# Eighteen taps of a depthwise convolution move from TensorE to VectorE, beside the attention's first heads

### Which function is being tuned?

```python
for l in range(DEPTH):                      # DEPTH = 2
    z = rms_norm(x, norm_mix[l]) @ w_in[l]
    (q_a, k_a, v_a, q_h, i_h, f_fw, f_bw, g_h, a_c, g_c) = split(z)
    o_att = block_attention(rope(rms_norm(q_a)), rope(rms_norm(k_a)), v_a)   # 8 heads, 2 for keys
    o_hg = hgrn2_bidirectional(q_h, i_h, f_fw, f_bw, g_h, ...)
    o_cv = conformer_conv(a_c, g_c, ...)
    x = x + concatenate([o_att, o_hg, o_cv]) @ w_out[l]
    h = rms_norm(x, norm_mlp[l])
    x = x + square(relu(h @ w_mlp_in[l])) @ w_mlp_out[l]

def conformer_conv(a, gate, w_dw, b_dw, ln_g, ln_b):
    u = a * sigmoid(gate)                            # 256 tokens x 256 channels
    y = depthwise_conv(u, w_dw, padding=15)          # 31 taps per channel
    return silu(layer_norm(y + b_dw, ln_g, ln_b))
```

### Which lines change?

The last 18 taps of the second channel tile are computed by VectorE, 3 after each of the first two parts of the rotary embedding, and 6 in each of the first two turns of other work in the attention, into W. The bias is put in with the first of them, and the sum is added when the tile leaves PSUM. ScalarE makes 44 diagonals instead of 62 per layer.

```diff
-TAPS_AT = [6, 6, 8, 6] + [9] * 4
+TAPS_AT = [4, 4, 4, 6, 7, 7, 6, 6]
+PE_TAPS = sum(TAPS_AT)
+DVE_TAPS_AT = [3, 3, 6, 6]
...
+                conv = [PE_TAPS - CONV_K]
+
+                def conv_taps(k):
+
+                    for i in range(conv[0], conv[0] + DVE_TAPS_AT[k]):
+                        u = UP[:, 1, i:i + TOK]
+                        if i == PE_TAPS - CONV_K:
+                            v.step(dve.tensor_scalar(W[:, 256:512], u, par(l, "cw", CONV_K + i), par(l, "cb", 1), ALU.mult, ALU.add))
+                        else:
+                            v.step(dve.scalar_tensor_tensor(out=W[:, 256:512], in0=u, scalar=par(l, "cw", CONV_K + i), in1=W[:, 256:512],
+                                                            op0=ALU.mult, op1=ALU.add))
+                    conv[0] += DVE_TAPS_AT[k]
...
                     v.step(dve.tensor_tensor(QK[:, 2 * j:2 * j + n, :], M[2][:, 0:256 * n].rearrange("p (a t) -> p a t", t=TOK),
                                              cst("sin").unsqueeze(1).to_broadcast([P, n, TOK]), ALU.mult), sem("rot_read"))
+                    if j < 2:
+                        conv_taps(j)
...
                 def other_outputs(n):
 
+                    if n < 2:
+                        conv_taps(2 + n)
                     if n == 1:
...
                     elif n == 2:
-                        dve.wait_ge(sem("diag_used"), 2 * CONV_K * (l + 1))
-                        for ct in range(2):
-                            c = slice(256 * ct, 256 * ct + 256)
-                            v.step(dve.tensor_scalar(AC[:, c], PS[1][:, c], par(l, "cb", ct), None, ALU.add), sem("cy0_ready"))
+                        dve.wait_ge(sem("diag_used"), PE_TAPS * (l + 1))
+                        v.mark(dve.tensor_scalar(AC[:, 0:256], PS[1][:, 0:256], par(l, "cb", 0), None, ALU.add), sem("cy0_ready"))
+                        v.step(dve.tensor_tensor(AC[:, 256:512], PS[1][:, 256:512], W[:, 256:512], ALU.add), sem("cy0_ready"))
```

More of the change, by code:

```diff
@@ L501, in diags @@
                     for n in range(n0, n1):
-                        m = 2 * CONV_K * l + n
+                        m = PE_TAPS * l + n
                         if n >= DIAGS:
@@ L1541, in taps @@
                         ct, i = divmod(n, CONV_K)
-                        pe.wait_ge(sem("diag_ready"), 2 * CONV_K * l + n + 1)
-                        pe.matmul(PS[1][:, 256 * ct:256 * ct + 256], DG[:, n % DIAGS, :], UP[:, ct, i:i + TOK], start=(i == 0), stop=(i == CONV_K - 1))\
+                        pe.wait_ge(sem("diag_ready"), PE_TAPS * l + n + 1)
+                        pe.matmul(PS[1][:, 256 * ct:256 * ct + 256], DG[:, n % DIAGS, :], UP[:, ct, i:i + TOK], start=(i == 0), stop=(i == CONV_K - 1 or n == PE_TAPS - 1))\
                           .then_inc(sem("diag_used"), 1)
```

### Where does the old version spend its time?

One profiled execution on the slowest core, in us unless ns is written; L12 is line 12 of the kernel. 1 busy time (PEld: TensorE's weight loads), 2 busy tenths in 40 slices (PEclk: granted clock), 3 DMA queues, 4 the chain that ended last, 5 costly groups with the idle time before them and its releaser, 6 DMA issues.

```text
span 2895.3 us, 45749 instructions
## 1 busy us (share of the span) xinstructions
PE 2780.2 (96%) x18734; PEld 2510.5 (87%) x18734; DVE 1734.0 (60%) x2778; ACT 1281.7 (44%) x1467; POOL 130.1 (4%) x58
## 2 busy tenths in 40 slices
PE   7989999899999999999999999988999999999997
PEld 7969989689886899999999888977999999999886
DVE  4645546556452599945555566555799845555565
ACT  4354433645344354444444444443454444444442
POOL 0000000000000330000000000000600000000000
PEclk9999999999997999999999999999999999999999
DMA  6204543135541345566556666422435755665672
GB/s 253 100 30 149 187 157 132 44 117 189 189 153 59 135 144 195 216 245 218 210 209 218 214 238 243 178 88 91 164 140 206 263 217 209 210 217 199 235 262 87
DMA packets 73035, 507.63 MB, mean 175 GB/s; under 512 B 8113, under 2 KB 8385, under 8 KB 18241
## 3 DMA queue, kind: packets, MB, share of 16 engines
q1 hardware_dynamic: 58576, 424.70, 40.9%
q10 hardware_dynamic: 5616, 47.45, 4.0%
q0 software_dynamic: 8704, 33.56, 3.5%
HBM read 467.93 MB, written 37.75 MB: 175 GB/s over the span
## 4 chain that ended last, share of the span: by engine, by line
PE 87%; DVE 9%; issue 1%; ACT 1%; DMA 1%; ACTq 0%; DVEq 0%
PE lin L1376 17%; PE lin L1377 17%; PE lin L1378 17%; PE m L1377 8%; PE m L1376 8%; PE m L1378 8%; PE m L1783 4%; PE lin L1543 1%; DVE lo L846 1%; PE m L1487 1%; PE m L1508 1%; PE m L1702 0%; PE m L1763 0%; PE m L1361 0%; PE m L1520 0%
## 5 line engine op out<-in xcount | busy, mean ns | idle before, releaser
L846 DVE TENSOR_TENSOR lo<-raw,hi 128x2048 fp32r<-128x2048 f32 x381 | 871.3, 2291 | 690.3 <-ACT hi L434 689.6
L1376 PE MATMUL lin<-xh,hi 128*128 128x256 f32 x3408 | 984.6, 289 | 17.0 <-DVE xl L858 6.1
L434 ACT ACTIVATE hi<-raw 128x2048 fp32r<-128x2048 f32 x403 | 769.9, 1912 | 500.1 <-PE m L1378 346.4
L1377 PE MATMUL lin<-xl,hi 128*128 128x256 f32 x3408 | 967.1, 284 | 0.0
L1378 PE MATMUL lin<-xh,lo 128*128 128x256 f32 x3408 | 966.6, 284 | 0.0
L1376 PEld LDWEIGHTS lin<-xh,hi 128*128 128x128 f32 x3408 | 654.5, 192 | 26.1 <-DVE lo L846 10.5
L1377 PEld LDWEIGHTS lin<-xl,hi 128*128 128x128 f32 x3408 | 654.8, 192 | 3.6 <-issue 1.0
L1378 PEld LDWEIGHTS lin<-xh,lo 128*128 128x128 f32 x3408 | 654.5, 192 | 0.0
L1377 PE MATMUL m<-lo,ah 128*128 128x512 f32 x1024 | 402.9, 393 | 0.0
L1376 PE MATMUL m<-hi,ah 128*128 128x512 f32 x1024 | 400.7, 391 | 0.0
L1378 PE MATMUL m<-hi,al 128*128 128x512 f32 x1024 | 399.0, 390 | 0.0
(11 more groups left out here) (306 smaller groups left out, 2691.5 us busy)
## 6 DMA issues: line engine op xcount, KB each, us to landing
raw<-stream SPq DMA_DIRECT2D x403, 1024.0 KB, 4.8
gate_table<-stg ACTq DMA_DIRECT2D x16, 2048.0 KB, 11.1
g<-gate_table POOLq DMA_DIRECT2D x32, 1024.0 KB, 8.1
rows<-rows ACTq DMA_DIRECT2D x4, 1024.0 KB, 6.9
x_scratch<-x ACTq DMA_DIRECT2D x2, 1024.0 KB, 4.2
x<-x_scratch ACTq DMA_DIRECT2D x2, 1024.0 KB, 6.9
x<-mem SPq DMA_DIRECT2D x1, 1024.0 KB, 7.3
x<-x ACTq DMA_DIRECT2D x1, 1024.0 KB, 7.3
```

The costliest lines, as they stand in the source:

```text
L434: act.activation(HI[i % SLOTS][:], RAW[:, i % SLOTS, :], ACT.Copy).then_inc(hi_ready, 1)
L846: dve.tensor_tensor(LO[i % SLOTS][:], RAW[:, i % SLOTS, :], HI[i % SLOTS][:].bitcast(F32), ALU.subtract).then_inc(lo_ready, 1)
L1376: pe.matmul(out_, ah, bh, start=first, stop=False, **kw)
L1377: pe.matmul(out_, ah, bl, start=False, stop=False, **kw)
```

### How long did it take before?

| | |
|---|---|
| time, median of 3 runs | 2905.2 us (2902.95 to 2905.4) |
| the profiled execution | 2897.12 us |
| its span | 2895.3 us |
| TensorE busy | 2780.2 us, 96% of the span |
| VectorE busy | 1734.0 us, 60% |
| ScalarE busy | 1281.7 us, 44% |
| records of taps on TensorE, both layers | 248, two for a tap |

### What was expected?

Where VectorE arrives last, TensorE waits for it; these shifts sum to 0 to 0.1 us per layer. Half of up to 6 us for clock falls was counted, and 2907.5 us forecast, range 2902 to 2913 us.

### Faster or slower?

Change in run time: +0.34%.

The changed kernel took 2911.48 us in the median of 9 runs (2908.91 to 2914.57); the kernel before took 2905.2 us beside it. The ratio is 1.0034, with a 95% interval of 1.0024 to 1.0044. A second measurement, on another occasion, gave 2911.73 us beside 2905.15 us, a ratio of 1.0025 (1.0015 to 1.0035). The change makes the kernel slower by a quarter to a third of a per cent: the ratios say 7 to 10 us, the medians lie 6.3 and 6.6 us apart.

What follows compares the result with a forecast made beforehand.

Steps and rivals of the forecast that it cites:

- A tap's price on either engine: Convolution taps in the attention stretch: 0.45 us each on TensorE, 0.52 us on VectorE; per layer 8.1 us less, 9.4 us more.
- The chain of waits: TensorE's waits for VectorE ahead of the heads' transposes: earlier and later arrivals sum to 0 to 0.1 us per layer.
- The price of the clock: TensorE's clock falling behind new gaps of about 4 and 3 us: up to 1.5 us each, 6 us in two layers, half counted.
- the likeliest case: Whole kernel: time within 0.2% of before, chance 0.66.
- The strongest way to the other side: Attention stretch: head 0's chain and removed taps gain 2 us a layer, clock stays up: 2901 us; faster by over 0.2%, chance 0.08.
- the forecast's best case: Whole kernel at 2901 us, by 2 us gained a layer with TensorE's clock staying up; faster by over 0.2%, chance 0.08.

### Why was the prediction right in its chain and wrong in the price of the clock?

**A tap's price on either engine: right.** The forecast took 0.45 us for a tap on TensorE and 0.52 us on VectorE. With the clock held up, 7 taps took 3.19 us; VectorE's six took 3.09 us.

**The chain of waits: right, term by term.** The forecast said that the taps in the rotary embedding are free on VectorE and bring head 0's transposes 1.7 us earlier; they came 1.6 us earlier. It said that six taps ahead of head 1's scaling make its transposes 1.4 us late, behind a gap of some 4 us; they came 1.5 us late, behind 4.25 us. It said that head 2's are about 2.7 us late and that the missing taps return that by head 3. In a run whose two gaps were filled with idle products, they were 2.8 us late and head 3's 0.1 us. With the twelve taps beside the heads simply left out, the kernel took 2890.6 us beside 2903.0: what TensorE is spared is real, and VectorE's taps in the chain give it back, but for a remainder of up to 2 us that is told below.

**The price of the clock: wrong in size, and the clock is the main cause of the measured loss, with 4.6 of 6.6 us.** The forecast saw that the gaps would let TensorE's clock fall, put it at up to 1.5 us for each of the four gaps, two a layer, and counted half, 3 us in all. The step that failed is this term. In the first profile of the changed kernel the gap ahead of head 1 cost 2.9 us in layer 1 (transposes of 1.12 instead of 0.66 us, 7 taps of 5.68 instead of 3.19) and the gap ahead of head 2 cost 1.7 us (6 taps of 4.44 instead of 2.76); in layer 2 they cost 2.4 and 1.7 us. That is 8.7 us, above even the forecast's upper end of 6 us. And the clock fell again at the later heads, at other places than before, for 2.9 us in layer 1 and 1.2 us in layer 2 more than in the profile of the kernel before; the forecast put this at nothing. The two mixing stretches became 12.8 us longer. The size had been read from the one fall in the profile of the kernel before, as a mean over five microseconds, between heads where TensorE had little to do; behind the new gaps stand taps, which keep TensorE at work at the lower clock, each of them on the path.

**What the clock explains, and what stays open.** With idle products put into TensorE's waits and nothing else moved, the changed kernel took 2898.1 us instead of 2911.7, with a granted clock of 1.00 throughout the heads, and the kernel before, filled in the same way, 2896.1 instead of 2905.2. So the kernel before already lost 9.0 us that go with the clock (its executions of 2905 us had a mean granted clock of 0.982, the filled ones 0.986 to 0.988); its profile, of an execution of 2897.1 us, doesn't show them, and the forecast didn't count them. The changed kernel lost 13.6 us. The difference, 4.6 us, is the clock's part of the 6.6 us between the two medians. The other 2.0 us remain between the two filled kernels, whose mixing stretches are equal (84.4 and 84.4 us against 84.7 and 84.3 us); their cause is not shown.

**The range and the likeliest case.** The time lay within the forecast's range, 2902 to 2913 us; the likeliest case, within 0.2% of before, did not come. The forecast's own terms add up to 2908.2 us (2905.2 and 3); for the 0.7 us down to its 2907.5 it gives no reason. At the clock term's upper end, 6 us, the same sum would have given about 2911 us, near the measured 2911.5, but by luck: the loss in the profiles was larger than 6 us, and the clock's part between the medians smaller. The strongest way to the other side, in which the lead of head 0 and the removed taps come out ahead by 2 us a layer, needed the clock to stay up. With only the taps of the rotary part moved, where no gap ahead of head 3 was over 1.5 us, the clock fell all the same and took the lead back: 2903.2 us beside 2903.0.

### What carries over to other kernels?

Work that fills a wait of TensorE may be worth more than its length: taking it out opens a gap, and what follows the gap can run at half the clock, so a move that is neutral by durations can lose. Price such a gap from the products that stand behind it, at up to twice their length (here 5.0 to 5.7 us for 3.2), and look at the rest of the stretch too, since the falls came at new places. And where an engine waits in any case, a few idle products into a bank that is written next anyway are a cheap trial: here they took 9 us off the kernel before by themselves, more than the 4 us that the forecast's best case hoped for from the change.

### What did the runs show of the hardware?

The clock fell behind two gaps as short as 1.44 and 1.13 us, one soon after the other. In the kernel with only the rotary part moved, behind these gaps in the second layer it was 0.66 over the next 5 us, and 9 taps took 5.84 us; in the first layer gaps of 1.45 and 1.13 us at the same place left it at 1.00, and the 9 taps took 4.15 us. The same program, the same waits, and two outcomes: where the clock falls isn't settled by the gap alone.

The Trainium skill ("TensorE: Matmul & The Clock Gate", Part 1, the HAM clock gate) says that the gate passes either the whole clock or half of it, and that the number of slow products at a kernel's start differs from run to run of the same kernel. The traces agree, in the middle of a kernel too: the clock stood at 1.00 throughout the filled heads and at 0.50 from 165 to 170 us behind the first gap, and 7 taps behind that gap took 5.68 and 5.12 us in the two layers of one profile of the changed kernel, and 5.33 and 5.03 us in those of another.

The times of a kernel with such gaps spread with the clock. Beside the filled kernels, the kernel before took 2896.3 to 2906.4 us, with mean granted clocks from 0.987 down to 0.981, while the same kernel filled took 2893.9 to 2897.2 us at 0.986 to 0.988. One profile of a kernel whose executions spread like that shows one of its cases, and differences of a few microseconds between single profiles have to be read stretch by stretch.
